# Code order of the experts' loop on TensorE: the wide beginning moved to the wide code, the loop's head at a fixed place

## The edit

The wide expert's beginning is no longer between the head and the branch blocks; it stands at the start of each wide code. The widths are then told apart one by one (64, 128, 144, 192, 256), so the narrow code comes right behind the head's branch. Ahead of the head the address is aligned so that the head is instruction 108 of a block of 256; the engine gets there by the branch that was there before. The arithmetic is the same.

```diff
+FETCHED = 256
+HEAD_AT = 108
...
             nc.regs_mov(turn, 0)
+            if begin:
+                eng.addr_align(FETCHED, offset=HEAD_AT, max_nops=0)
             eng.br(f"{name}_head")
...
-                def run(w, whole=True):
+                def run(w):
                     again = eng.mark_branch_hint_location()
-                    if whole and begin and w > P:
+                    if begin and w > P:
                         begin(e, w)
                     body(e, w)
...
-                def wide_near(narrow, full, wide, others):
-
-                    eng.br_lt(n, full + 1, on_true=f"{name}_upto{full}", on_false=f"{name}_over{full}")
-                    with nc.body(f"{name}_over{full}", valid_engines=[eng.engine]):
-                        eng.br_lt(n, wide + 1, on_true=f"{name}_upto{wide}", on_false=f"{name}_over{wide}")
-                    with nc.body(f"{name}_upto{wide}", valid_engines=[eng.engine]):
-                        start = eng.mark_branch_hint_location()
-                        begin(e, wide)
-                        eng.br(f"{name}_rest{wide}").branch_hint(start)
-                    with nc.body(f"{name}_upto{full}", valid_engines=[eng.engine]):
-                        pick((narrow, full), "x")
-                    with nc.body(f"{name}_rest{wide}", valid_engines=[eng.engine]):
-                        run(wide, False)
-                    with nc.body(f"{name}_over{wide}", valid_engines=[eng.engine]):
-                        pick(others, "x")
-
-                if begin:
-                    wide_near(*WIDTHS[0:3], WIDTHS[3:])
-                else:
-                    pick(WIDTHS, "")
+                pick(WIDTHS, "x" if begin else "")
```

## The program it belongs to

```python
def moe_swiglu(h, router_w, router_b, w_gate, w_up, w_down):
    logits = jnp.einsum('bsd,de->bse', h, router_w) + router_b
    top_vals, top_idx = lax.top_k(logits, TOP_K)            # 2 of 8
    top_w = jax.nn.softmax(top_vals, axis=-1)
    combine = jnp.sum(jax.nn.one_hot(top_idx, N_EXPERTS) * top_w[..., None], axis=-2)
    y = jnp.zeros_like(h)
    for e in range(N_EXPERTS):                               # D_FF_EXPERT = 3584
        y = y + combine[..., e:e + 1] * swiglu(h, w_gate[e], w_up[e], w_down[e])
    return y
```

## Where the time went without the edit

| | |
|---|---|
| median of three runs | 2420.12 us |
| profiled execution, its span | 2415.4 us |
| TensorE busy with matmuls | 2368.4 us, 98% |
| hardware queue of the weights, share of 16 DMA engines | 58.2% |
| GB/s in the last 17 of 40 slices (60 us each) | 247 394 424 289 186 375 422 419 206 381 421 425 231 358 417 426 295 |
| L2972, the narrow gate and up products | 272.1 us busy, 17.1 us idle before them |

### Its profile

How to read it: one execution, slowest core, us unless ns; L and a number is a source line. 1 busy time by engine, 2 the same in 40 slices (tenths; PEclk the granted TensorE clock), 3 DMA queues, 4 the chain that set the end, 5 groups by cost and what they waited for, 6 DMA issues and landing times.

```text
span 2415.4 us, 30120 instructions
## 1 busy us (share of the span) xinstructions
PE 2368.4 (98%) x12002; PEld 1576.6 (65%) x12003; DVE 935.5 (39%) x1962; ACT 365.3 (15%) x988; POOL 55.4 (2%) x110
## 2 busy tenths in 40 slices
PE   9999999999999999999999999999999999999997
PEld 8956466669665666676788756699754445444553
DVE  4565233255564356755687462100211011101021
ACT  2254010012351100011000112100110010101111
POOL 0000000000000000000000000000000000000000
PEclk9999999999999999999999999999999999999999
DMA  7422343444322777454577469974999599958997
GB/s 277 149 111 97 113 173 141 152 177 167 128 81 94 270 297 299 194 194 192 227 302 308 167 247 394 424 289 186 375 422 419 206 381 421 425 231 358 417 426 295
DMA packets 78990, 617.61 MB, mean 256 GB/s; under 512 B 5984, under 2 KB 6112, under 8 KB 39184
## 3 DMA queue, kind: packets, MB, share of 16 engines
q1 hardware_dynamic: 73920, 558.39, 58.2%
q0 software_dynamic: 4656, 56.47, 5.6%
q10 hardware_dynamic: 288, 0.90, 0.1%
HBM read 614.69 MB, written 1.05 MB: 255 GB/s over the span
## 4 chain that ended last, share of the span: by engine, by line
PE 92%; DMA 4%; DVE 2%; ACT 1%; issue 1%; SPq 0%; POOL 0%; DVEq 0%; POOLq 0%; ACTq 0%
PE S L2972 9%; PE T L2592 9%; PE S L2974 8%; PE G L2331 6%; PE G L2608 5%; PE G L2986 4%; PE G L2988 4%; PE G L2363 3%; PE G L2546 3%; PE G L2871 3%; DMA big<-in_moe_pack 3%; PE S L2852 2%; PE G L2674 2%; PE T L3038 2%; PE G L2558 2%; PE G L3065 2%
## 5 line engine op out<-in xcount | busy, mean ns | idle before, releaser
L2186 DVE TENSOR_TENSOR turns<-S,turns 128x128 f32<-128x128 f32 (+2 forms) x105 | 35.5, 338 | 664.6 <-ACT turns L1280 664.6
L2972 PE MATMUL S<-big,hT 128*64 128x256 f32 x2240 | 272.1, 386 | 17.1 <-DMA big<-in_moe_pack 10.2
L2972 PEld LDWEIGHTS S<-big,hT 128*64 128x64 f32 x2240 | 157.1, 138 | 126.6 <-issue 44.2
L2592 PE MATMUL T<-hT,big 128*128 128x256 f32 x960 | 217.1, 379 | 1.1 <-ACT big L1168 1.1
L2592 PEld LDWEIGHTS T<-hT,big 128*128 128x128 f32 x960 | 182.1, 190 | 49.5 <-issue 27.7
L2974 PE MATMUL S<-big,hT 128*128 128x512 f32 x448 | 201.3, 593 | 0.3
L2974 PEld LDWEIGHTS S<-big,hT 128*128 128x128 f32 x448 | 82.8, 190 | 94.7 <-issue 94.7
L2363 PE MATMUL G<-big,hT 128*128 128x384 f32 x320 | 109.0, 490 | 0.8 <-ACT big L1058 0.8
L1285 ACT ACTIVATE pT<-T 128x128 f32<-128x128 f32 (+1 forms) x98 | 30.2, 308 | 518.9 <-PE T L2951 518.9
L2331 PE MATMUL G<-big 128*128 128x186 f32 (+1 forms) x536 | 91.8, 322 | 0.0
L2331 PEld LDWEIGHTS G<-big 128*128 128x128 f32 x536 | 86.6, 190 | 0.2
(11 more groups left out here) (500 smaller groups left out, 3494.6 us busy)
## 6 DMA issues: line engine op xcount, KB each, us to landing
big<-in_moe_pack SPq DMA_DIRECT2D x112, 2048.0 KB, 12.8
big<-in_moe_pack SPq DMA_DIRECT2D x72, 1024.0 KB, 10.0
big<-in_w_ff SPq DMA_DIRECT2D x32, 2048.0 KB, 8.0
big<-in_ada_pack POOLq DMA_DIRECT2D x24, 2048.0 KB, 12.2
big<-in_ffn_pack SPq DMA_DIRECT2D x11, 3072.0 KB, 12.7
big<-in_gate_pack SPq DMA_DIRECT2D x16, 1536.0 KB, 6.4
consts<-in_moe_pack SPq DMA_DIRECT2D x24, 1024.0 KB, 11.4
big<-in_proj_pack SPq DMA_DIRECT2D x15, 1488.0 KB, 6.4
```

The costliest lines, as they stand in the source:

```text
L2592: ins = mm(up_bank(c, f), w[:, k, f * P:(f + 1) * P], hT[:, k, :], start=(k == 0), stop=(k == KD - 1))
L2972: ins = mm(S[s % 2][f * FEW:(f + 1) * FEW, 0:SEQ], hTe[:, k, 0:FEW], wt[:, k, f * SEQ:(f + 1) * SEQ], start=(k == 0), stop=(k == KD - 1))
```

## Measured

New time over old: 1.0024, so close to no change.

The changed kernel takes 2425.56 us (median of 18 runs, 2420.0 to 2431.43), the kernel before 2418.4 us in the same comparison: ratio 1.0024, 95% interval 1.0016 to 1.0032, that is 5.8 us (3.9 to 7.7) more; the two medians lie 7.2 us apart. The execution that was profiled is the slowest of the 18 (2431.43 us, span 2429.6 us, mean granted clock 0.989, where the seven of up to 2422.57 us have 0.993 to 0.995), so its rows are read one by one and not its span.

The account below looks back on a forecast made before the run. TensorE was taken to set the experts' pace until the sixth expert's end, then the weight queue. First saving -5.2 plus wide branch +2.5 gave about -2.7 us, so 2417.4 us, range 2410.5 to 2423.0.

Parts of the forecast that it names:

- What goes away: At the two heads where a narrow expert follows a full one: 3.46 us wait plus 1.7 us slow products, about 5.2 us each.
- What the wide start costs: Far branch to the wide code at 1551 us, on limiting TensorE: adds 1.5 to about 5 us, taken as 2.5.
- Only the first saving carries: Saving at 1977 us, TensorE limiting, reaches the end; that at 2223 us, weight queue full, is worth about nothing.
- The strongest other side: Full experts behind narrow ones miss too: two 5.2 us stalls beside the wide one, near 2428 us; slower overall given 0.16.

## Review

### Why the prediction was wrong

The main cause: the change moved the wide expert's beginning out of the block of code that holds the loop's head, to a place where only 27 instructions are left in a block of 256. In the changed kernel TensorE waits 8.17 us before the wide expert's first product, where it waited 1.95 us for VectorE before, and 2.46 us more ten products on, where the count of instructions puts the end of the block; at the slow clock the 64 products take 2.9 us longer. So the wide expert's start costs 11.6 us more than before. Against it stand the two savings, 10.2 us together, of which the last expert gives 3.4 us back; that leaves 11.6 - 6.8 = 4.8 us, and measured were 5.8 us more (3.9 to 7.7). In the five kernels with the wide beginning far from the head that first wait was 6.46 to 8.17 us, in the three with it near the head 1.95 us. With the beginning near the head and the same savings got by placing the code otherwise, the kernel is 5.8 us faster than before (ratio 0.9976, 0.9967 to 0.9986).

The far start alone does not make the kernel slower than before. With the code shifted by 29 instructions, so that the wide code begins a block, the wait of 8.10 us stays, the second wait is gone, and the kernel took 2417.35 us (ratio 0.9992, 0.9982 to 1.0001). That this is almost the time that was forecast is luck: there the wide start cost 8.5 us more, not 2.5, and the savings brought more than the one that was counted.

- **What goes away: right.** The forecast was that two waits of 3.46 us, with slow products behind them, about 5.2 us each, go where a narrow expert follows a full one. Both are gone; the first 32 products there take 3.67 us with no wait ahead of them. But it isn't the order that does it: with the new order alone they still wait 4.15 and 4.42 us. It is the place of the code. With the head at instruction 137 of its block, where the full code's branch back to the head is the last instruction of a block, there is no wait; five instructions on, where that branch passes into a new block, TensorE waits 4.04 and 4.11 us and the time rises by about 11 us. In the old order with the head at 16, a full code that ended at 27 of its block left waits of 4.85 and 4.72 us, and one moved to end at 70 left none. So in these runs the narrow expert waited where the branch back stood at 4, 26 or 27 of its block, and not where it stood at 70, 226 or 255. In the kernel before it stood at about 175 and the wait was 3.46 us all the same; there the narrow code began in another block than the head. That the head's block is sent for ahead only in the block that holds the branch back is the reading behind this; the runs fit it, and none took away the branch hints to test it. The Trainium skill, page "Runtime: NRT & Kernel Launch", section "Instruction fetch mechanics", says that code is loaded in blocks of 256 instructions and that a taken branch out of what is held waits for the load. The five instructions above agree with the block's size.
- **What the wide start costs: the step that failed.** It was put at 2.5 us, between 1.5 and 5, as one more wait of the 3.46 us kind, in part hidden behind the 1.95 us that the wide expert waits for VectorE anyway. It measured 11.6 us. The shape (the wait moves to the wide expert, on the limiting engine) was right; the size was not. The 3.46 us were the wait at one branch, and taken as the price of any. The runs show that the price differs from branch to branch: nothing, 3.5 to 5 us, or 6.5 to 8 us, by where the code lay that was left and entered. Moving the tests on that way into the head's block took 1.7 us off the wait (to 6.46 us); the rest of its length over the 4 to 5 us of the narrow experts stays open. And the alignment chosen put the wide code's start at 229 of a block, so that a second wait came, a term that the prediction did not have.
- **Only the first saving carries: right in direction, too strict.** The forecast was that the second saving is worth about nothing, since the weight queue is full by then. With both waits gone and nothing added, the last expert begins 10.2 us earlier and ends 7.5 us earlier in the profile. So of the second saving about half was left there, not nothing. The eight profiles agree: the last expert takes 94.7 to 96.1 us in the four kernels in which narrow experts wait for code, and 98.8 to 99.9 us in the four in which they don't, so some 3 to 5 of the 10.2 us are given back there.
- **The strongest other side: the right sign by another way.** It had full experts behind narrow ones wait for their code. They did not: in the changed kernel the full expert's products begin 0.6 us after the last scatter product has begun, with no wait on record.

The profiled execution of the changed kernel also has 12 us of slow clock from 1744 us on, while TensorE is busy, which cost 6.6 us; the kernel with the tests moved shows a stretch from 1744 to 1752 us, the other five kernels tried do not. These two are the kernels with a second wait in the wide expert's start; whether the stretch belongs to the kernel or to the one execution that was profiled is not shown. It is not in the sums above, and what brings it is open. Of the difference of about 8 us between the changed kernel and the one with the wide code at a block's beginning, only 3.1 us are shown in the wide expert's start.

### What to carry to other kernels

Where a loop branches to code of several thousand instructions, the code behind a taken branch is a cost of its own: look in the timeline for idle time before a body's first instruction that nothing ends ("issue"), and count instructions to see what lies in the head's block. A saved wait of 3 to 5 us at one branch must not be priced against the same number at another: in these runs it was 0 to 8 us, and what went with it was whether the target lay in the head's block, where in its block the branch back stood, and how much of the target's block was left. Change the place of the code first, with the order left as it is: here one alignment in front of the head and one of 43 instructions in front of the full code gave 5.8 us, and the new order lost as much.

### What was not expected of the hardware

- Five instructions of offset change the whole kernel by about 11 us (ratio 0.9992 with the head at 137, 1.0038 at 142).
- The end of a block of code cost time where the block was entered by a branch near its end: 2.46 us after ten products of 64, with the instruction count and the trace agreeing on the place. The same section of the Trainium skill says that crossing a block is mostly hidden. Here it was not. The ten products and the wait are together 5.2 us, near the 4 to 5 us that a narrow expert waited elsewhere, so the products may have covered a part of a load of that length; that is an estimate from these rows. In the kernel with the wide code at its block's start no wait stands among the 64 products.
- The waits of 3.46 to 4.85 us ahead of narrow experts left a lower clock behind them: the first 32 products took 5.11 to 6.58 us in place of 3.67 us, 1.4 to 2.9 us more. After the 8.17 us at the wide expert the granted clock was 0.50. The 1.95 us at the wide expert's old place had slow products behind it in one profile (9.77 us for the 64 products) and not in two others (8.10 us).
